# First block's residual loaded and split tile by tile, exponential of its norm moved into the projection

**Profile.** One profiled execution on the slowest core, in us unless ns is written; L12 is line 12 of the kernel. 1 busy time (PEld: TensorE's weight loads), 2 busy tenths in 40 slices (PEclk: granted clock), 3 DMA queues, 4 the chain that ended last, 5 costly groups with the idle time before them and its releaser, 6 DMA issues. The chain is left out here.

```text
span 4664.7 us, 48669 instructions
## 1 busy us (share of the span) xinstructions
PE 3999.8 (86%) x18926; PEld 3307.3 (71%) x18926; DVE 2069.2 (44%) x2016; ACT 1118.7 (24%) x1342; POOL 940.7 (20%) x673
## 2 busy tenths in 40 slices
PE   7875799999979986754899999989843969999997
PEld 6863678888868766643688888867733957888885
DVE  3466353352543546354332231453567434452452
ACT  2413211011222234234211111243154442001011
POOL 1210212222212220200222222221120412222222
PEclk9987899999989988877999999999966989999998
DMA  3210111111124322341111111122261431111111
GB/s 119 94 51 0 46 50 45 49 49 45 49 86 134 107 80 53 109 146 49 47 45 50 47 47 49 46 81 77 86 172 37 129 130 42 49 50 45 49 46 57
DMA packets 450973, 319.69 MB, mean 69 GB/s; under 512 B 100276, under 2 KB 420276, under 8 KB 450840
## 3 DMA queue, kind: packets, MB, share of 16 engines
q1 hardware_dynamic: 441480, 283.72, 20.8%
q10 hardware_dynamic: 9360, 34.21, 1.8%
HBM read 245.22 MB, written 72.66 MB: 68 GB/s over the span
## 5 line engine op out<-in xcount | busy, mean ns | idle before, releaser
L166 POOL TENSOR_TENSOR c_wlo<-c_raw,c_whi 128x1024 fp32r<-128x1024 f32 (+1 forms) x291 | 746.0, 2564 | 2706.0 <-ACT c_whi L161 2706.0
L161 ACT ACTIVATE c_whi<-c_raw 128x1024 fp32r<-128x1024 f32 (+1 forms) x291 | 306.5, 1053 | 2167.4 <-PE ff_acc L195 1540.6
L193 PE MATMUL ff_acc<-c_hi,c_whi 128*128 128x512 f32 x1728 | 675.2, 391 | 0.0
L194 PE MATMUL ff_acc<-c_lo,c_whi 128*128 128x512 f32 x1728 | 672.6, 389 | 0.0
L195 PE MATMUL ff_acc<-c_hi,c_wlo 128*128 128x512 f32 x1728 | 672.2, 389 | 0.0
L194 PE MATMUL ff_acc<-ulo,c_whi 128*128 128x512 f32 x1376 | 543.5, 395 | 0.0
L193 PE MATMUL ff_acc<-uhi,c_whi 128*128 128x512 f32 x1376 | 541.8, 394 | 0.0
L195 PE MATMUL ff_acc<-uhi,c_wlo 128*128 128x512 f32 x1376 | 539.6, 392 | 0.0
L193 PE MATMUL in_acc<-c_hi,c_whi 128*128 128x512 f32 x912 | 365.7, 401 | 17.9 <-POOL c_wlo L166 17.9
L193 PEld LDWEIGHTS ff_acc<-c_hi,c_whi 128*128 128x128 f32 x1728 | 324.9, 188 | 68.7 <-issue 1.5
L194 PEld LDWEIGHTS ff_acc<-c_lo,c_whi 128*128 128x128 f32 x1728 | 324.9, 188 | 68.6 <-issue 1.5
(11 more groups left out here) (592 smaller groups left out, 5707.1 us busy)
## 6 DMA issues: line engine op xcount, KB each, us to landing
c_raw<-in_w_in SPq DMA_DIRECT2D x73, 512.0 KB, 4.1
c_raw<-in_w_ff SPq DMA_DIRECT2D x64, 512.0 KB, 4.0
proj<-c_tot ACTq DMA_DIRECT2D x49, 512.0 KB, 2.7
c_raw<-in_w_gu SPq DMA_DIRECT2D x44, 512.0 KB, 3.8
c_raw<-in_w_mlp_up SPq DMA_DIRECT2D x32, 512.0 KB, 4.1
c_raw<-in_w_mlp_down SPq DMA_DIRECT2D x32, 512.0 KB, 3.9
c_raw<-in_w_out SPq DMA_DIRECT2D x24, 512.0 KB, 4.0
proj<-c_tot ACTq DMA_DIRECT2D x16, 520.0 KB, 2.7
```

Of the source, the lines that this page charges most:

```text
L161: act.activation(s.whi[b][:, 0:kt, :], s.raw[b][:, 0:kt, :], ACT.Copy).then_inc(s.hi[b], 1)
L166: pool.tensor_tensor(s.wlo[b][:, 0:kt, :], s.raw[b][:, 0:kt, :], s.whi[b][:, 0:kt, :].bitcast(F32), ALU.subtract).then_inc(s.lo[b], 1)
L193: pe.matmul(out, s.whi[b][:, k, :], x_hi, start=(k == 0), stop=False)
L194: pe.matmul(out, s.whi[b][:, k, :], x_lo, start=False, stop=False)
```

**Old kernel.**

| what | before |
|---|---|
| median of three runs | 4668.69 us |
| the profiled execution's own time | 4666.52 us |
| its span | 4664.7 us |
| busy, share of the span: PE, PEld, DVE, ACT, POOL | 86%, 71%, 44%, 24%, 20% |
| mean granted clock of TensorE | 0.928 |
| DMA, mean over the span | 69 GB/s |

**Computes.**

```python
def rmsnorm(x, g):
    xf = x.astype(jnp.float32)
    y = xf * lax.rsqrt(jnp.mean(xf * xf, axis=-1, keepdims=True) + EPS)
    return (y * g.astype(jnp.float32)).astype(x.dtype)
...
def reference(x, meta_tokens, norm_mix_g, w_in, ...):
    x = first_block(x, meta_tokens, norm_mix_g, w_in, ...)   # starts: h = rmsnorm([meta; x], norm_mix_g); proj = h @ w_in (1024 x 2048)
    x = second_block(x, ...)
    return third_block(x, ...)
```

**Change tried.** The stage "start" is gone. A new first stage, `first_norm`, loads the parameters, then h in eight transfers of one tile each with a semaphore for each, the first weight tile queued behind h's second tile, the second weight tile and the two constants behind h's last. ScalarE makes a tile's upper part and, for five of the eight tiles, its square, as the tile lands; VectorE squares the other three (1, 4, 7) and makes the lower parts. TensorE adds up all eight squared tiles, four matmuls for each; before, VectorE first added five of them into one, and TensorE summed four tiles. The stage ends with the logarithm; the exponential is now done by ScalarE in `dense` (`head="exp"`), ahead of its loop, and VectorE waits for it before the first scaling. A logarithm of one small tile is put first on ScalarE.

```diff
--- before.py
+++ after.py
@@ -231,6 +231,9 @@
 
 def roots_of(act, s, c, how):
 
+    if how == "exp":
+        act.activation(c.inv[:, :], c.inv[:, :], ACT.Exp, scale=-0.5).then_inc(s["n_root"], 1)
+        return
     act.wait_ge(s["n_eps"], 1)
     act.wait_ge(s["n_summed"], 1)
     to = c.inv[:, 0:SEQ] if how == "one" else c.tot[0][:, 0:SEQ]
@@ -396,7 +399,7 @@
 
             @block.tensor
             def _(pe):
-                if head is not None:
+                if head in ("one", "two"):
                     sums_of(pe, s, g, c, head)
                 for it in range(tiles):
                     middle = (lambda: side.middle(pe, it)) if at_side(it) else None
@@ -694,46 +697,56 @@
                 sp.wait_ge(s["stored"], 16 * KD)
 
 
-def norm_h(nc, name, g, c, gain, T, W):
-
-
-
-    with stage(nc, name, "eps", "sq_a", "sq_d", "sq_p", "added", "summed", "logged", "rooted", "upper", "lower",
-               "w_in0", "w_in1", "w_hi", "w_lo") as s:
+def first_norm(nc, g, c, a, gain, T, W):
+
+
+    by_vector = (1, 4, 7)
+    with stage(nc, "n1", *[f"h_in{k}" for k in range(KD)], "par_in", "w_in0", "w_in1", "const_in", "ones", "eps", "prod",
+               "warm", "sq_a", "sq_d", "summed", "logged", "upper", "lower", "w_hi", "w_lo") as s:
         buf = [s.sb(f"buf{k}", [P, T]) for k in range(KD)]
-        tot, low = s.sb("tot", [P, T]), s.sb("eps", [P, 1])
+        low, tiny = s.sb("eps", [P, 1]), s.sb("tiny", [P, 1])
         acc = s.ps("acc", [P, 4, 512])
-        inv, gained = c.inv[:, 0:T], g.uhi
+        inv = c.inv[:, 0:T]
         n, w = cuts(T)
         x = lambda k: g.h[:, k, 0:T]
+        gained = lambda k: g.par[:, gain + k:gain + k + 1]
         with nc.Block() as block:
+            @block.sync
+            def _(sp):
+                Wt = W.rearrange("(k p) c -> p k c", p=P)
+                sp.dma_start(g.par[:, :], a["par"]).then_inc(s["par_in"], 16)
+                for k in range(KD):
+                    sp.dma_start(x(k), a["h0"][k * P:k * P + P, :]).then_inc(s[f"h_in{k}"], 16)
+                    if k == 1:
+                        sp.dma_start(c.raw[0][:, :, :], Wt[:, :, 0:P]).then_inc(s["w_in0"], 16)
+                sp.dma_start(c.raw[1][:, :, :], Wt[:, :, P:2 * P]).then_inc(s["w_in1"], 16)
+                sp.dma_start(g.ident[:, :], a["ident"]).then_inc(s["const_in"], 16)
+                sp.dma_start(g.mean64[:, :], a["mean64"]).then_inc(s["const_in"], 16)
+                sp.wait_ge(s["const_in"], 32)
 
             @block.scalar
             def _(act):
-                def upper(k):
-                    act.activation(gained[:, k, 0:T], x(k), ACT.Copy, scale=g.par[:, gain + k:gain + k + 1])\
-                       .then_inc(s["upper"], 1)
-
-                for k in range(3, KD):
-                    act.activation(buf[k][:, :], x(k), ACT.Square).then_inc(s["sq_a"], 1)
-                for k in range(5):
-                    upper(k)
+                def weights(b):
+                    act.wait_ge(s[f"w_in{b}"], 16)
+                    act.activation(c.whi[b][:, :, :], c.raw[b][:, :, :], ACT.Copy).then_inc(s["w_hi"], 1)
+
+                act.wait_ge(s["eps"], 1)
+                act.activation(tiny[:, :], low[:, :], ACT.Ln).then_inc(s["warm"], 1)
+                act.wait_ge(s["par_in"], 16)
+                for k in range(KD):
+                    act.wait_ge(s[f"h_in{k}"], 16)
+                    act.activation(g.uhi[:, k, 0:T], x(k), ACT.Copy, scale=gained(k)).then_inc(s["upper"], 1)
+                    if k not in by_vector:
+                        act.activation(buf[k][:, :], x(k), ACT.Square).then_inc(s["sq_a"], 1)
+                    if k == 4:
+                        weights(0)
+                weights(1)
                 act.wait_ge(s["summed"], 1)
-                act.wait_ge(s["eps"], 1)
                 act.activation(sliced(inv, T), flat(acc, T), ACT.Ln, scale=1.0 / D, bias=low[:, 0:1])\
                    .then_inc(s["logged"], 1)
-                act.wait_ge(s["logged"], 1)
-                act.activation(inv, inv, ACT.Exp, scale=-0.5).then_inc(s["rooted"], 1)
-                for k in range(5, KD):
-                    upper(k)
-                for b in range(2):
-                    act.wait_ge(s[f"w_in{b}"], 16)
-                    act.activation(c.whi[b][:, :, :], c.raw[b][:, :, :], ACT.Copy).then_inc(s["w_hi"], 1)
 
             @block.gpsimd
             def _(pool):
-                for k in (1, 2):
-                    pool.tensor_tensor(buf[k][:, :], x(k), x(k), ALU.mult).then_inc(s["sq_p"], 1)
                 for b in range(2):
                     pool.wait_ge(s["w_hi"], b + 1)
                     pool.tensor_tensor(c.wlo[b][:, :, :], c.raw[b][:, :, :], c.whi[b][:, :, :].bitcast(F32),
@@ -742,36 +755,29 @@
             @block.vector
             def _(dve):
                 dve.memset(low[:, :], EPS).then_inc(s["eps"], 1)
-                dve.tensor_tensor(buf[0][:, :], x(0), x(0), ALU.mult).then_inc(s["sq_d"], 1)
-
-                dve.wait_ge(s["sq_a"], 2)
-                dve.tensor_tensor(tot[:, :], buf[3][:, :], buf[4][:, :], ALU.add).then_inc(s["added"], 1)
-                for k in range(5, KD):
-                    dve.wait_ge(s["sq_a"], k - 2)
-                    dve.wait_ge(s["added"], k - 4)
-                    dve.tensor_tensor(tot[:, :], tot[:, :], buf[k][:, :], ALU.add).then_inc(s["added"], 1)
+                dve.memset(g.ones[:, :], 1.0).then_inc(s["ones"], 1)
+                dve.wait_ge(s["par_in"], 16)
+                for m, (one, two) in enumerate((("gf1", "g2"), ("gf2", "g3"))):
+                    p, q = (g.par[:, g.col[name]:g.col[name] + KD] for name in (one, two))
+                    dve.tensor_tensor(g.prod[:, m, :], p, q, ALU.mult).then_inc(s["prod"], 1)
                 for k in range(KD):
+                    dve.wait_ge(s[f"h_in{k}"], 16)
+                    if k in by_vector:
+                        dve.tensor_tensor(buf[k][:, :], x(k), x(k), ALU.mult).then_inc(s["sq_d"], 1)
                     dve.wait_ge(s["upper"], k + 1)
-                    dve.scalar_tensor_tensor(g.ulo[:, k, 0:T], x(k), g.par[:, gain + k:gain + k + 1],
-                                             g.uhi[:, k, 0:T].bitcast(F32), ALU.mult, ALU.subtract)\
-                       .then_inc(s["lower"], 1)
+                    dve.scalar_tensor_tensor(g.ulo[:, k, 0:T], x(k), gained(k), g.uhi[:, k, 0:T].bitcast(F32), ALU.mult,
+                                             ALU.subtract).then_inc(s["lower"], 1)
 
             @block.tensor
             def _(pe):
-
-                parts = [(buf[0], "sq_d", 1), (buf[1], "sq_p", 1), (buf[2], "sq_p", 2), (tot, "added", KD - 4)]
-                for m, (t, sem, count) in enumerate(parts):
-                    pe.wait_ge(s[sem], count)
+                pe.wait_ge(s["ones"], 1)
+                for k in range(KD):
+                    mine = k in by_vector
+                    pe.wait_ge(s["sq_d" if mine else "sq_a"], len([m for m in range(k + 1) if (m in by_vector) == mine]))
                     for j in range(n):
-                        mm = pe.matmul(acc[:, j, 0:w], g.ones[:, :], t[:, j * w:j * w + w], start=(m == 0),
-                                       stop=(m == len(parts) - 1))
+                        mm = pe.matmul(acc[:, j, 0:w], g.ones[:, :], buf[k][:, j * w:j * w + w], start=k == 0,
+                                       stop=k == KD - 1)
                 mm.then_inc(s["summed"], 1)
-
-            @block.sync
-            def _(sp):
-                Wt = W.rearrange("(k p) c -> p k c", p=P)
-                for b in range(2):
-                    sp.dma_start(c.raw[b][:, :, :], Wt[:, :, b * P:b * P + P]).then_inc(s[f"w_in{b}"], 16)
 
 
 def norm(nc, name, g, src, groups, gain, T):
@@ -1200,9 +1206,9 @@
     with nc.sbuf_tensor("y1", [P, KD, T1], F32) as y:
         g.y = y
         with chain_of(nc, g, "c1", u=False) as c:
-            norm_h(nc, "n1", g, c, g.col["g1"], T1, a["w_in"])
+            first_norm(nc, g, c, a, g.col["g1"], T1, a["w_in"])
             dense(nc, "in1", g, c, a["w_in"], TILES_1, T1, (g.uhi, g.ulo), proj,
-                  beside=lru_beside(g, proj, a["lru_wa"], a["lru_wx"]), ready=True)
+                  beside=lru_beside(g, proj, a["lru_wa"], a["lru_wx"]), ready=True, head="exp")
         conv_mixer(nc, g, proj)
         norm(nc, "no1", g, g.y[:, :, META:T1], [(0, 4), (4, KD)], g.col["go1"], SEQ)
     c = g.open(2)
@@ -3885,25 +3891,6 @@
         g.par = sb("par", [P, par_cols])
         g.ones, g.ident, g.mean64 = sb("ones", [P, P]), sb("ident", [P, P]), sb("mean64", [P, P])
         g.prod, g.last = sb("prod", [P, 2, KD]), sb("rw_last", [P, 3, NCH])
-        with stage(nc, "start", "loaded", "ones") as s:
-            with nc.Block() as block:
-                @block.sync
-                def _(sp):
-                    T = a["h0"].shape[1]
```

(14 more changed lines are left out.)

**After the run.** Change in run time: -0.42%.

| | before | after |
|---|---|---|
| median (six runs of each) | 4664.96 us | 4646.52 us |
| lowest to highest | 4660.52 to 4674.69 us | 4644.68 to 4649.50 us |
| ratio to before, 95% interval | | 0.9958 [0.9946, 0.9971] |
| the profiled execution's own time | 4666.52 us | 4645.64 us |
| its span | 4664.7 us | 4643.8 us |

The account below looks back on a forecast made before the run. The prediction took a row of waiting stages as the bound, with ScalarE limiting the first: first matmul 16 us earlier plus 0.5 us for the clock, 4668.7 - 16.5 = 4652.2 us, range 4645 to 4660.

Parts of the forecast that it names:

- The main cause: First stage: loading and computing overlap after the change, where before nothing computed until 14.34 us; first matmul 16 us earlier.
- ScalarE as the limit: First stage: from the third tile at 9 us, ScalarE's upper parts, squares and weight copies take 13.2 us, to 22 us.
- What ends the stage: End of first stage: GpSimd's second lower part adds 2.6 us, to 24.7 us; the logarithm ends beside it at about 24 us.
- The change of stages: Between first stage and projection: 2.7 us, a little more with more semaphores to clear; first matmul at 27.5 us.
- The exponential: In the projection: hidden behind the first product, which takes over ten us.
- The clock: Projection's first product: half clock for some 6 us cost 3 us before; with TensorE idling less, 0.5 us gain counted.
- one term: Projection's first matmul: 27.5 us instead of 43.45 us, 16 us earlier.
- the other: Clock in the projection's first product: 0.5 us gain counted.
- that the end moves as the first matmul does: Whole kernel: it ends after a row of stages, each waiting for the one before; the change moves the projection's first matmul.
- the base: Whole kernel: the time before the change from which the sum subtracts 16.5 us, 4668.7 us.
- The way to end slower that was feared: Long rest of the kernel: granted clock, 0.928 on average, comes out 0.006 lower, costing 26 us: 4678 us.

**Why the prediction was right, and where its terms were off.**

The prediction was 4652 us with a range of 4645 to 4660 and 0.68 for faster by over 0.3%; measured 4646.5 us, faster by 0.4%. The main cause is the one named. The kernel before waits for all of its loads together and computes nothing until 14.3 us, and the changed one works on each tile of the residual as it lands. With every other part of the change kept and only the overlap taken away (ScalarE and VectorE held until the whole residual had landed), the projection's first matmul moved from 29.1 to 39.2 us, and the kernel took 4655.2 us instead of 4646.5. That is 10.05 of the 14.3 us by which the first matmul came earlier; of the whole gain of 18.4 us it is 8.7 us by these two medians, and 6.1 us by what each gained over the kernel before in its own session (12.3 and 18.4 us).

**ScalarE as the limit: right; its end was met by two errors that cancel.** Forecast was an unbroken run from the third tile, held back by the weights queued ahead of it, at 9 us to 22 us; it went from 10.2 to 22.4 us. The tile came 1.2 us later than forecast. The twelve pieces took 12.2 us and not 13.2: the records' lengths (1.15 us for an upper part, 1.05 for a square) were as before, but each overlaps the next by about 0.1 us, which a sum of mean lengths counts twice. That the end was met to 0.4 us is in part luck.

**What ends the stage: the wrong engine, 1.5 us too early.** The prediction had GpSimd's second subtraction end the stage at 24.7 us, with the logarithm done beside it at 24 us. GpSimd ended at 25.1 us, but VectorE's last lower part ended at 26.15 and the logarithm at 26.1. The missed step is that VectorE and GpSimd work at the same time in the new order. A lower part of VectorE that takes 1.30 us alone took 3.39 us, since it waited for GpSimd's subtraction, and an earlier pair took 4.19 us; with that the last square, TensorE's sums and the logarithm came later as well. With GpSimd's subtractions left out all lower parts took 1.30 us and the first matmul stood at 28.3 instead of 29.1 us. The change of stages behind it took 3.0 us where 2.7 was counted. So the gain at the first matmul was 14.3 us and not 16.

**The exponential: hidden, as said.** In the changed kernel it ended at 31.3 us, 11 us before the first scaling. Put back into the first stage, its table load (1.28 us) and itself (1.07 us) delayed the first matmul by 2.2 us. In the kernel before, moved alone, it gained 0.9 us there, and 4663.3 us against 4667.5 is no difference that its interval bears out (0.9982 to 1.0001). So it is a smaller part of the gain. The rest, about 2 us of the 14.3, was not taken apart; ScalarE's first table load, now at 0.7 us while the engine waits for the first tile, the second one, which the logarithm no longer needs (before they stood at 15.2 and 26.7 us, 1.28 us each), and the earlier split of the first weights lie there.

**The clock: mis-sized, to the good, and as far as the runs show by luck.** 0.5 us were counted for it. The first product took 13.1 us instead of 14.5 us: 1.4 us. Before, the granted clock was still 0.50 in the window 2.6 to 5.6 us after the first matmul; after, it was 0.82 in the window 2 to 5 us behind it. That is not shown to come from the shorter idle time of TensorE (4.2 us instead of 16.1): the changed kernel without GpSimd's subtractions was idle for 4.1 us and took 14.3 us for the product, and the kernel before with its start delayed was idle for 30.4 us and took 13.2 us. The sum at the end of the product is 15.7 us, beside 16.5 in the prediction: one term came 1.7 us short and the other 0.9 us over.

**What the prediction assumed and the runs do not bear out: that the end moves as the first matmul does.** 18.4 us were measured. The changed kernel with 14.3 us of useless squares put behind its first stage started its projection at the same 43.5 us as the kernel before, and took 4660.5 us against 4666.9: 6.4 us less, 1.9 to 10.3 by the interval. Against the changed kernel itself (4646.5 us, in another session) the same delay cost 14.0 us. So about 14 us of the gain are the earlier start, and some 4 to 6 us come from elsewhere. The kernel that waited for the whole residual points the same way: its first matmul was 4.3 us earlier than before the change, and it was 12.3 us faster (8.4 to 18.2 by the interval). In the traces the difference lies in later stages with unchanged code, mostly block 2's mixer (901.1 us before, 898.1 after, 894.4 to 904.3 in one execution each of eight kernels). Its cause stays open: whether the new program has it or only its executions was not tested with repeated traces, nor was a kernel that keeps the old first stage and merely places the later code differently. The 15.7 us alone would have given 4649.3 us, also within the range and faster by 0.34%, little over the 0.3% that was named; the rest brought it down to 1.5 us above the range's lower end. A part of the distance from 4652 is the base: the sum started from 4668.7 us, the median of three runs, and that of six is 4665.0.

The way to end slower that was feared, a granted clock 0.006 lower over the long rest, did not come: it was 0.928 before and 0.929 after.

**What to carry to other kernels.**

A first stage that waits for one large load can start on its first tile; here that gave 10 of the 14.3 us at the first matmul, and ScalarE's work per tile, not the loads, set the pace from the third tile on. When work of VectorE and GpSimd is brought side by side, count a VectorE instruction with two SBUF inputs that starts beside one of GpSimd's as ending behind it (here 3.39 us for one of 1.30), and do not add up mean lengths of instructions that follow each other closely: here that was 13.2 us for 12.2. A gain of some 15 us at the start of a 4.7 ms kernel can be read in the trace at the first matmul to a tenth of a us, while the whole time carries unchanged stages that differ by up to 10 us between traces of eight kernels; a kernel that only delays the start helps to tell the two apart.

**What the runs showed of the hardware.**

- A VectorE instruction with two inputs in SBUF, issued while GpSimd subtracts two SBUF tiles, ended 1.09 us after GpSimd did (3.39 us for one of 1.30 us). One that was already running was not slowed: a square of 1.23 us, begun at 21.61 us, ran across the start of GpSimd's at 22.45. The wait goes the other way too: GpSimd's first square before the change took 2.99 us beside a VectorE square, its second 1.92 us.
- A table load of ScalarE took 1.28 us, and the activation behind it started within 0.02 us (load at 25.99, exponential at 27.29 us). The Trainium skill, "ScalarE: Activation LUTs", section "What ACT_TABLE_LOAD costs", gives the same 1283 ns for the load, and with a drain of 1380 ns 2.66 us for each switch of sets. No such drain shows here; the exponential put back delayed the first matmul by 2.2 us, its own 1.07 us included, so the measurement decides for at most 1.3 us.
- A delay of the start is not always paid one to one: 14.4 us at the first matmul of the kernel before became 20.3 us at the end (15.4 to 28.0 by the interval), with block 2's mixer at 904.3 us instead of 901.1 in one trace of each.
- How long TensorE had been idle did not decide how long it then worked at the lower clock: the same first product took 14.3 us behind 4.1 us of idle time and 13.2 us behind 30.4 us, with 13.1 and 13.3 us behind 4.2 and 4.1 us in two other kernels.
- Instructions of ScalarE that follow each other overlap in the trace by about 0.1 us: an upper part of 1.16 us at 10.21 us, the square behind it at 11.27 us.
